# Choosing the sixteen best of 112 pairs in place of 256, with a 16-bit table of numbers

### What is the reference?

```python
scores = jnp.einsum('thpd,hpnd->thpn', q, keys)          # p: two halves, n: 128 keys
s_top, i_top = lax.top_k(scores, 16)
cand = (s_top[:, :, 0, :, None] + s_top[:, :, 1, None, :]).reshape(t, 8, 256)
c_score, c_idx = lax.top_k(cand, 16)
i1 = jnp.take_along_axis(i_top[:, :, 0], c_idx // 16, axis=-1)
i2 = jnp.take_along_axis(i_top[:, :, 1], c_idx % 16, axis=-1)
expert = i1 * 128 + i2
gates = jax.nn.softmax(c_score, axis=-1)
# per token: a = gelu(x . u_tab[expert]);  y = sum over experts of gates * a * v_tab[expert]
```

### What does the change do?

If pairs are written (a, b) by ranks from 0, a pair with (a+1)(b+1) over 16 has at least 16 pairs that are no worse. Kept are the pairs with a < 4 (4 x 16) and those with a >= 4 and b < 4 (12 x 4), 112 in all, stored one after the other; two sums write them. A place c among them is turned back into ranks by arithmetic: a = max(c >> 4, (c >> 2) - 12), b = c - 4a - min(12a, 48). The table IF of the halves' numbers becomes 16-bit, as OH is. The price of a `pairs` step in the static schedule goes from 4.3 to 3.3.

```diff
-HEAD = {"best": 5.0, "pairs": 4.3, "numbers": 4.4}
+HEAD = {"best": 5.0, "pairs": 3.3, "numbers": 4.4}
+FEW = 4
+KEEP = 16 * FEW + (16 - FEW) * FEW
...
-        T16, I16, IF = buf("T16", 2, 2, 16), buf("I16", 2, 2, 16).bitcast(U32), buf("IF", 4, 16)
+        T16, I16, IF = buf("T16", 2, 2, 16), buf("I16", 2, 2, 16).bitcast(U32), buf("IF", 4, 16, dt=U16)
...
-                    e.tensor_tensor(PAIR[j].rearrange("p (a b) -> p a b", a=16),
-                                    T16[:, j, 0, :].unsqueeze(2).to_broadcast([P, 16, 16]),
-                                    T16[:, j, 1, :].unsqueeze(1).to_broadcast([P, 16, 16]), ALU.add).then_inc(
-                                        *d_exp.mark("pair", t, h, j))
+                    e.tensor_tensor(PAIR[j][:, 0:16 * FEW].rearrange("p (a b) -> p a b", a=FEW),
+                                    T16[:, j, 0, 0:FEW].unsqueeze(2).to_broadcast([P, FEW, 16]),
+                                    T16[:, j, 1, :].unsqueeze(1).to_broadcast([P, FEW, 16]), ALU.add)
+                    e.tensor_tensor(PAIR[j][:, 16 * FEW:KEEP].rearrange("p (a b) -> p a b", b=FEW),
+                                    T16[:, j, 0, FEW:16].unsqueeze(2).to_broadcast([P, 16 - FEW, FEW]),
+                                    T16[:, j, 1, 0:FEW].unsqueeze(1).to_broadcast([P, 16 - FEW, FEW]),
+                                    ALU.add).then_inc(*d_exp.mark("pair", t, h, j))
...
-                top_sixteen(("best", t, h), [(CSC[:, h + j, :], CIX[:, h + j, :], PAIR[j]) for j in range(2)])
+                top_sixteen(("best", t, h), [(CSC[:, h + j, :], CIX[:, h + j, :], PAIR[j][:, 0:KEEP]) for j in range(2)])
...
-                e.tensor_scalar(HLI[:, :, 1, :], CIX[:, h:h + 2, :], 15, None, ALU.bitwise_and).then_inc(
+                e.tensor_scalar(HLI[:, :, 1, :], CIX[:, h:h + 2, :], 2, None, ALU.logical_shift_right).then_inc(
                     *d_exp.mark("hli", t, h))
+                hl = HL.rearrange("p (l s j) -> p l s j", l=2, s=2)
+                first, second = hl[:, :, 0, :], hl[:, :, 1, :]
                 w.wait_ge(*d_exp["hli", t, h])
-                e.tensor_copy(HL, HLI.rearrange("p l s j -> p (l s j)")).then_inc(*d_exp.mark("hl", t, h))
+                e.scalar_tensor_tensor(first, HLI[:, :, 1, :], 12.0, HLI[:, :, 0, :], ALU.subtract, ALU.max).then_inc(
+                    *d_exp.mark("first", t, h))
+                w.wait_ge(*d_exp["first", t, h])
+                e.tensor_scalar(EX[:, :, 0, :], first, 12.0, 48.0, ALU.mult, ALU.min).then_inc(
+                    *d_exp.mark("past", t, h))
+                w.wait_ge(*d_exp["past", t, h])
+                e.scalar_tensor_tensor(EX[:, :, 1, :], first, 4.0, EX[:, :, 0, :], ALU.mult, ALU.add).then_inc(
+                    *d_exp.mark("row", t, h))
+                w.wait_ge(*d_exp["row", t, h])
+                e.tensor_tensor(second, CIX[:, h:h + 2, :], EX[:, :, 1, :], ALU.subtract).then_inc(
+                    *d_exp.mark("hl", t, h))
```

### What did one profiled run look like?

The page is one execution under the profiler, slowest core; times in us unless marked ns, Lnnn a source line. Parts: engine busy times, 40 slices in busy tenths (PEclk is TensorE's granted clock), DMA queues, the critical chain, the costliest instruction groups (busy, mean ns, idle before and its releaser), DMA issues.

```text
span 2549.8 us, 24714 instructions
## 1 busy us (share of the span) xinstructions
PE 2194.9 (86%) x8724; PEld 1523.0 (60%) x8724; DVE 1563.9 (61%) x3489; ACT 614.6 (24%) x1765; POOL 958.5 (38%) x772
## 2 busy tenths in 40 slices
PE   8999999999988989898999989779333699999991
PEld 7777768846857856676687646648232544444440
DVE  0123311103427768899687776968989988666667
ACT  1233222103112122432121112011998700000000
POOL 0000000000003444555366665625687255655554
PEclk9999999999989997898999999889555899999996
DMA  5522344444338887798899999968799499999997
GB/s 175 167 87 88 123 141 149 150 147 137 128 112 287 287 295 261 260 322 299 288 383 398 387 378 322 341 228 295 251 322 327 135 336 395 410 409 409 409 409 276
DMA packets 296688, 683.53 MB, mean 268 GB/s; under 512 B 21234, under 2 KB 134130, under 8 KB 296308
## 3 DMA queue, kind: packets, MB, share of 16 engines
q0 software_dynamic: 110592, 402.70, 42.7%
q1 hardware_dynamic: 180192, 267.59, 30.5%
q10 hardware_dynamic: 5780, 11.66, 1.4%
HBM read 679.78 MB, written 2.10 MB: 267 GB/s over the span
## 4 chain that ended last, share of the span: by engine, by line
PE 42%; DVE 26%; DMA 17%; POOL 9%; issue 4%; ACT 2%; DVEq 0%; ACTq 0%; POOLq 0%
PE bank L635 40%; POOL SLOT L2322 9%; DVE SLOT L1765 9%; DMA SLOT<-in_peer_v,EI 8%; DMA SLOT<-in_peer_u,EI 7%; DVE ACC L1779 3%; PE bank L662 2%; DVE X L1779 1%; DVE H L1697 1%; DMA W<-in_w_in 1%; DVE PB L1318 1%; DVE OH L1669 1%; DVE OH L1664 1%; DVE EX L1672 1%; DMA W<-in_cmp_k_w 1%
## 5 line engine op out<-in xcount | busy, mean ns | idle before, releaser
L2322 POOL DMA_INDIRECT SLOT<-in_peer_u,EI x512 | 658.7, 1287 | 1334.3 <-DVE EI L1681 807.5
L635 PE MATMUL bank<-HT,W 128*128 128x256 f32 x4032 | 916.4, 388 | 19.3 <-issue 6.6
L635 PEld LDWEIGHTS bank<-HT,W 128*128 128x128 f32 x4032 | 777.1, 195 | 137.9 <-issue 16.4
L1765 DVE CUSTOM_DVE_ANT_0 SLOT<-SLOT,H 128x1024 f32<-128x1024 f32 x384 | 454.1, 1222 | 52.2 <-DMA SLOT<-in_peer_u,EI 50.9
L2322 POOL DMA_INDIRECT SLOT<-in_peer_v,EI x256 | 299.6, 1170 | 234.0 <-DVE ACC L1779 104.1
L635 PE MATMUL bank<-H,SPREAD 128*128 128x512 f32 x680 | 304.1, 598 | 6.9 <-DMA H<-in_peer_v 6.6
L635 PEld LDWEIGHTS bank<-H,SPREAD 128*128 128x128 f32 x680 | 125.4, 190 | 179.7 <-issue 130.7
L1779 DVE SCALAR_TENSOR_TENSOR X<-SLOT,AA,X 128x1024 f32<-128x1024 f32 x128 | 164.4, 1285 | 77.3 <-DMA SLOT<-in_peer_v,EI 74.2
L1765 DVE CUSTOM_DVE_ANT_0 SLOT<-SLOT,ACC 128x1024 f32<-128x1024 f32 x128 | 154.8, 1224 | 68.1 <-DMA SLOT<-in_peer_u,EI 67.8
L1779 DVE SCALAR_TENSOR_TENSOR ACC<-SLOT,AA,ACC 128x1024 f32<-128x1024 f32 x128 | 164.1, 1282 | 19.9 <-DMA SLOT<-in_peer_v,EI 14.5
L635 PE MATMUL bank<-JK,SPREAD 128*128 128x512 f32 x344 | 156.7, 599 | 3.7 <-DMA JK<-in_peer_v 3.7
(11 more groups left out here) (312 smaller groups left out, 2275.6 us busy)
## 6 DMA issues: line engine op xcount, KB each, us to landing
W<-in_w_in SPq DMA_DIRECT2D x68, 1024.0 KB, 6.2
W<-in_w_up SPq DMA_DIRECT2D x44, 1024.0 KB, 6.5
H<-in_peer_v SPq DMA_DIRECT2D x85, 512.0 KB, 6.8
JK<-in_peer_v SPq DMA_DIRECT2D x43, 512.0 KB, 6.7
W<-in_w_down SPq DMA_DIRECT2D x20, 1024.0 KB, 8.1
W<-in_peer_wq SPq DMA_DIRECT2D x16, 1024.0 KB, 5.5
W<-in_w_o SPq DMA_DIRECT2D x8, 1024.0 KB, 5.4
W<-in_w_out SPq DMA_DIRECT2D x8, 1024.0 KB, 6.4
```

Source lines behind the costliest of these rows:

```text
L635: return e.matmul(out, lhsT, rhs, start=start, stop=stop)
L1765: e.tensor_tensor_reduce(out=x, in0=x, in1=NORMED[t], scale=1.0, scalar=0.0, op0=ALU.mult, op1=ALU.add, accum_out=AA[t % 2][:, k:k + 1]).t ...
L2322: e.indirect_dma_start(out=SLOT_OF[s], out_offset=None, in_=a["peer_v_2"] if i >= P else a["peer_u_2"], in_offset=bass.IndirectOffsetOnAxi ...
```

### How long did it take before?

| | before |
|---|---|
| median of 3 runs | 2544.81 us (2542.04 to 2548.11) |
| profiled execution, own time | 2551.59 us |
| its span in the trace | 2549.8 us |
| TensorE busy | 2194.9 us (86%) |
| VectorE busy | 1563.9 us (61%) |
| ScalarE busy | 614.6 us (24%) |
| GpSimd busy | 958.5 us (38%) |
| HBM read | 679.78 MB, 267 GB/s with the writes |

### What was expected?

VectorE, with ScalarE close beside it, was taken to bind from 1790 to 2050 us, TensorE and DMA behind that. About 4, about 2 and 1 to 2 us gave about 7 us less: 2538 us, range 2528 to 2546.

### What happened to the run time?

Faster: a run takes 0.6% less time than it did.

The kernel after took 2525.75 us (2521.51 to 2537.73), beside 2548.11 us for the kernel before in the same comparison. The ratio is 0.994, with a 95% interval of 0.9914 to 0.9965: 9 to 22 us less, 15 in the middle. The quotient of the two medians is 0.991 (22 us), just outside that interval; what follows uses the ratio on record. Two of the seven executions after took 2536 and 2538 us at a mean granted TensorE clock of 0.914, the other five 2522 to 2527 us at 0.918 to 0.920, so a median of so few can lie some us off. The profiled execution, one of the two slower ones, took 2537.73 us, its span is 2535.9 us, 13.9 us less than that of before, and VectorE was busy for 1539.1 us in place of 1563.9 us.

A forecast was written before the change was run, and what follows sets the result against it.

The forecast's parts named there:

- five steps ahead of 2050 us: Expert-choosing steps in the stretch from 1790 to 2050 us: about 4 us less, some of the saving hidden behind ScalarE.
- nothing behind 2050 us: Behind 2050 us TensorE is busy 331 of 340 us and the DMA engines are full; VectorE's saving there buys little.
- What a step saves: VectorE's net saving in each of sixteen expert-choosing steps: 0.85 to 1.4 us, 14 to 22 us in all.
- the lower bound that was worked out: The multiplication in a step, 1225 ns before: about 0.69 us if two 16-bit elements are handled at a time.
- The two sums in place of one: The sum of 256 pairs, 421 ns, becomes two parts that pay the fixed cost twice: no gain.
- The new arithmetic: In the numbers part, one small copy lost, four small operations of about 191 ns gained: about +0.65 us with gaps.
- 2 us between the groups: Two expert-choosing steps between the two groups of tokens: about 2 us less.
- 1 to 2 us beside the second group's first passes: A freer VectorE beside TensorE's first passes: 1 to 2 us less.
- The way to the other side: Lower schedule price pulls gathers forward, TensorE waits for VectorE more in the second group: 2551 us; chance of slower 0.10.

### Why was the prediction right in direction and half of the size?

Forecast were 7 us less (2538 us, from 2545): about 4 us from five steps ahead of 2050 us, some of each taken as hidden behind ScalarE, 3 to 4 us in the first group of tokens, and nothing behind 2050 us. Measured were 15 us less (9 to 22), a ratio of 0.994. The median of 2525.75 us lies below the stated range of 2528 to 2546 us, but the kernel before, too, had another median in that comparison; 0.994 of the 2544.81 us that the forecast started from is 2529.5 us, inside it.

**The main cause: VectorE's time in the expert-choosing steps of the second group of 256 tokens reaches the end.** A step (a `pairs` and a `numbers` part) got 1.43 us shorter: `pairs` from 4.56 to 2.90 us, `numbers` from 4.70 to 4.93 us in the mean. Eight of them make 11.5 us. With the change in the second group alone the kernel took 0.9955 of the time of before, 11.5 us less (interval 7 to 15). With 20.2 us of VectorE added to the same steps of the kernel before it took 18 us more (12 to 25). The 15 us of the whole change and the 11.5 us of the second group agree within their intervals. These intervals do not tell eight full steps from six (8.6 us less, 15.1 us more).

The eight casts that end the steps show where the time is gained (us from cast to cast, one trace each):

| kernel | 1st to 4th (three steps) | 4th to 5th (one) | 5th to 6th (one) | 6th to 8th (two) |
|---|---|---|---|---|
| before | 92.6 | 120.6 | 88.6 | 102.5 |
| change in the first group alone | 92.8 | 118.5 | 88.6 | 105.9 |
| change in the second group alone | 88.8 | 118.9 | 87.2 | 99.7 |
| after | 88.4 | 118.1 | 87.3 | 101.4 |
| after, old price in the schedule | 88.1 | 115.8 | 87.2 | 100.7 |
| after, 32-bit table | 89.9 | 124.2 | 87.5 | 100.6 |
| before, 16-bit table alone | 91.1 | 118.6 | 88.2 | 99.8 |
| before, VectorE time added | 100.3 | 127.1 | 91.1 | 105.3 |

The first and the last stretch as the traces have them, before, after, and with VectorE's time added:

```profile
L1681 DVE CAST EI<-IX x4: 181/182/182, 1751.3 to 1843.9; 128x32 uint32<-128x32 f32 x4
L1681 DVE CAST EI<-IX x3: 181/181/181, 2053.1 to 2155.6; 128x32 uint32<-128x32 f32 x3
```

```profile
L1700 DVE CAST EI<-IX x4: 180/181/181, 1745.3 to 1833.7; 128x32 uint32<-128x32 f32 x4
L1700 DVE CAST EI<-IX x3: 180/180/181, 2039.1 to 2140.5; 128x32 uint32<-128x32 f32 x3
```

```profile
L1682 DVE CAST EI<-IX x4: 181/181/182, 1748.0 to 1848.3; 128x32 uint32<-128x32 f32 x4
L1682 DVE CAST EI<-IX x3: 181/181/182, 2066.5 to 2171.8; 128x32 uint32<-128x32 f32 x3
```

In the stretches from the 1st to the 4th and from the 5th to the 6th cast VectorE waits for no gather in any trace, and they change by the steps' own length. With the whole change in the second group they are 3.8 to 4.5 us shorter where three steps make 4.3, and 1.3 to 1.4 us shorter where one makes 1.43; with VectorE's time added they are 7.7 and 2.5 us longer, where 7.6 and 2.5 were put in. In the two other stretches VectorE does wait for gathers. Its waits from the 6th to the 8th cast, before and after (us in total, times, longest):

```profile
DVE SLOT L1765 <- DMA SLOT<-in_peer_u,EI: 17.8, 18, 3.3
```

```profile
DVE SLOT L1784 <- DMA SLOT<-in_peer_u,EI: 19.3, 20, 2.5
```

There single traces scatter by more than a step is worth: without the change in the second group the stretch of the last two steps took 102.5 and 105.9 us, with it 99.7 to 101.4, where 2.9 less is due, and with 5.0 us added 105.3. So four steps are shown to count in full, and for those among the gathers it is not shown.

**What a step saves was forecast right, at the upper end.** 0.85 to 1.4 us was the range, 1.43 us the measure. Scans of 112 pairs took 269 ns, as forecast from those of 128; the multiplication took 691 ns, the lower bound that was worked out (0.69). The Trainium skill ("VectorE: DVE Perf Modes", "What auto-detection actually checks") lets an operation on two tensors make two results a cycle if every tensor is 16-bit with a step of one; this trace agrees, 1225 to 691 ns with one of three operands narrowed. Two terms were mis-sized, and partly cancel. The two sums in place of one were said to gain nothing, since each pays the fixed cost. Independent instructions overlap: two sums of 256 pairs started 0.34 us apart though each took 0.42, the four short ones 0.12 to 0.14 us apart though each took 0.20 to 0.22, so a step gained 0.17 us there. The new arithmetic, put at 0.65 us a step, cost 0.76 us in the mean (4.93 us beside 4.17 us with the 16-bit table alone).

**The step that failed: what was taken as hidden in the second group.** The prediction put its steps at about 4 us: five ahead of 2050 us, in part behind ScalarE, which is busy for 58.0 of 60 us beside VectorE from 1790 us, and the rest at nothing, because TensorE is busy for 331 of 340 us and the DMA engines are full from 2160 us on. The second group's change alone was worth 11.5 us (7 to 15), and ahead of 2053 us four steps alone shortened their stretches by 5.2 to 5.9 us: nothing of them was hidden. Behind 2050 us the chain of waits leads through VectorE's part of a step, but, as said, how much a step is worth there stays open. Only the stretch behind the last step behaves as forecast: from its cast to the end of the span it is 391.6 to 395.4 us in all eight traces, whatever the change.

That ScalarE hid nothing is seen in TensorE's wait for the weights of the second group's dense block (the product AA on VectorE), before, with the change in the second group alone, and with VectorE's time added there:

```profile
PE bank L1099 <- DVE AA L1771: 16.2, 1, 16.2
```

```profile
PE bank L1104 <- DVE AA L1833: 12.0, 1, 12.0
```

```profile
PE bank L1099 <- DVE AA L1772: 27.7, 1, 27.7
```

The first matmul that needs these weights waited 16.2 us for VectorE before, and 8.5 to 27.7 us in the eight traces: what ScalarE had to feed TensorE ahead of it was done in all of them. The wait does not follow the steps alone, since the gathers from the 4th to the 5th cast lie ahead of it: with the 32-bit table it was 18.1 us, more than before, although the steps were shorter.

**The first group gives nothing that can be measured.** Forecast were 2 us between the groups and 1 to 2 us beside the second group's first passes. With the change in the first group alone the ratio is 0.9995 (0.998 to 1.0009), 5 us less to 2 us more, at the same saving of VectorE time (1552.2 us busy, 1552.4 us with the second group's alone). The stretch from the second group's first matmul to its first product with the keys took 895.8 to 902.2 us in the four traces with 112 pairs in the first group and 897.8 to 904.1 us in the others. TensorE is busy for 89 to 90% of it; that it sets the pace there fits, but is not shown. So a term too large in the first group stood beside one too small in the second; that the sum came within half of the measure is in part luck.

**The way to the other side did not come.** The lower price of a step was feared to cost time by pulling gathers forward. With the price put back the ratio is 0.9951, with it changed 0.994, inside each other's intervals. It does move work: TensorE wins 6 to 9 us between 882 and 1034 us with the lower price, and 5 to 6 us of that are gone by 1710 us.

**How the gain splits stays open.** By the steps' lengths the 16-bit table is worth 0.53 us of a step, the 112 pairs with the new arithmetic the rest. The table alone gave 0.9989 (0.9973 to 1.0004), where 4.2 us or 0.9983 is due; the pairs alone 0.9987 (0.9969 to 1.0005), where 6.9 us or 0.9973 is due. Both intervals hold the due value, and neither excludes no effect. The two middles add up to 6 us, half of what both together gave; that the parts gain more together than apart is not excluded.

### What carries over to other kernels?

Busy shares of 97% on other engines do not tell that a third engine's time is free. Ask whether that engine itself ever waits in the stretch: where VectorE waited for no transfer, the stretch between two like instructions changed by the step's own saving, within 0.2 us a step, and by added work too; where it waited for gathers, single traces could not tell. Before a saving is counted, find the last instruction of its kind and the distance from there to the end. Equal savings can be worth all or next to nothing by the stage they lie in, and a kernel with the change in one stage alone tells which. Take a step's length from its first start to its last end, not from the sum of the rows' means.

### What was not expected of the hardware?

VectorE starts an independent instruction before the one ahead of it has ended by the profile: 0.12 to 0.14 us from start to start for sums of 64 and 48 elements that took 0.22 and 0.20 us. Dependent ones in the `numbers` step started 0.02 us after the end of the one before. The Trainium skill ("VectorE: DVE Perf Modes", "The DRAIN you can't avoid") has both: a flush behind every operation, and a next operation that starts earlier if it is not held; the starts here agree with the latter.

The copy of 64 numbers into the table took 208 ns behind sums of 256 elements and 285 ns behind those of 48. Its type made little difference: 205 ns for 16 bits behind the long sums, 281 ns for 32 bits behind the short ones. In both places the next instruction started 0.12 us behind its start, so the longer time cost nothing; why it is longer is open.
